# Loads by halves and held eight units back, and a reordered start and end, in an eight-core decoder block kernel

**Profile.** One profiled execution on the slowest core, in us unless ns is written; L12 is line 12 of the kernel. 1 busy time (PEld: TensorE's weight loads), 2 busy tenths in 40 slices (PEclk: granted clock), 3 DMA queues, 4 the chain that ended last, 5 costly groups with the idle time before them and its releaser, 6 DMA issues.

```text
span 599.8 us, 8810 instructions; the slowest of 8 cores (584.7 to 599.8 us)
## 1 busy us (share of the span) xinstructions
PE 560.3 (93%) x3441; PEld 486.9 (81%) x3441; DVE 374.4 (62%) x610; ACT 280.8 (47%) x388; POOL 43.8 (7%) x93
## 2 busy tenths in 40 slices
PE   3968999999999999999899999999879999999994
PEld 2846769888778889788687788888879999999993
DVE  3767553424874548275949979982923377777774
ACT  5655652225531134076555682926503355444443
POOL 5150000000000000302000020002000000000000
PEclk9979899999999999999899999999979999999999
DMA  7734007413243315756632228995989999999900
GB/s 222 243 118 162 11 0 230 157 36 105 72 140 114 120 35 160 198 163 161 158 95 78 79 53 266 318 294 172 139 311 306 328 340 330 334 328 327 341 1 35
DMA packets 40094, 106.15 MB, mean 177 GB/s; under 512 B 9347, under 2 KB 14979, under 8 KB 40054
## 3 DMA queue, kind: packets, MB, share of 16 engines
q1 hardware_dynamic: 36662, 97.97, 49.8%
q0 software_dynamic: 3392, 7.62, 6.4%
HBM read 98.50 MB, written 0.52 MB: 165 GB/s over the span
## 4 chain that ended last, share of the span: by engine, by line
PE 73%; DMA 11%; DVE 7%; ACT 5%; issue 2%; SPq 0%; POOL 0%; DVEq 0%; ACTq 0%; POOLq 0%
PE ps L1413 27%; PE ps L1379 13%; PE ps L1380 13%; PE ps L1381 13%; DMA w_raw<-wts 5%; DMA x_T<-xT 2%; PE ps L1617 2%; DMA stack<-xc_lo 2%; DMA rest_i<-mixed 2%; PE ps L1612 1%; DVE conv L1140 1%; ACT w_hi L771 1%; DVE x_sq L1056 1%; DVE w_lo L1021 1%; ACT lw L940 1%
## 5 line engine op out<-in xcount | busy, mean ns | idle before, releaser
L1413 PEld LDWEIGHTS ps<-h,w_raw 128*128 128x128 f32 x768 | 89.2, 190 | 1.8
L1413 PE MATMUL ps<-h,w_raw 128*128 128x130 f32 x768 | 89.5, 274 | 0.0
L771 ACT ACTIVATE w_hi<-w_raw 128x1024 fp32r<-128x1024 f32 (+1 forms) x55 | 55.2, 1006 | 64.0 <-PE ps L1381 42.2
L1413 PEld LDWEIGHTS ps<-hw,w_raw 128*128 128x128 f32 x688 | 79.5, 190 | 2.2 <-DVE m_a L1239 0.7
L1413 PE MATMUL ps<-hw,w_raw 128*128 128x130 f32 x688 | 80.6, 275 | 0.7 <-DVE m_a L1239 0.5
L1021 DVE TENSOR_TENSOR w_lo<-w_raw,w_hi 128x1024 fp32r<-128x1024 f32 x47 | 57.3, 1224 | 34.9 <-ACT w_hi L771 34.8
L1379 PE MATMUL ps<-h,w_hi 128*128 128x512 f32 x176 | 71.1, 404 | 0.0
L1380 PE MATMUL ps<-h,w_hi 128*128 128x512 f32 x176 | 69.8, 397 | 0.0
L1381 PE MATMUL ps<-h,w_lo 128*128 128x512 f32 x176 | 69.5, 395 | 0.0
L1140 DVE SCALAR_TENSOR_TENSOR conv<-x_at,prm,conv 128x1023 f32<-128x1023 f32 (+2 forms) x33 | 42.3, 1282 | 4.9 <-ACT conv L862 4.1
L1379 PE MATMUL ps<-w_hi,h 128*128 128x512 f32 x72 | 30.6, 425 | 10.3 <-DVE w_lo L1021 10.3
(11 more groups left out here) (279 smaller groups left out, 1060.9 us busy)
## 6 DMA issues: line engine op xcount, KB each, us to landing
w_raw<-wts SPq DMA_DIRECT2D x158, 512.0 KB, 18.5
x_T<-xT SPq DMA_DIRECT2D x8, 513.0 KB, 15.6
w_raw<-xrow SPq DMA_DIRECT2D x7, 512.0 KB, 5.6
stack<-xc_hi POOLq DMA_DIRECT2D x16, 160.0 KB, 6.7
w_raw<-wts SPq DMA_DIRECT2D x11, 128.0 KB, 10.6
w_raw<-wts SPq DMA_DIRECT2D x32, 40.0 KB
stack<-xc_lo POOLq DMA_DIRECT2D x8, 160.0 KB, 8.6
rest_r<-mixed POOLq DMA_DIRECT2D x8, 160.0 KB, 3.8
```

The lines of the kernel that those rows point to most:

```text
L771: fn(hi, raw(v), ACT.Copy).then_inc(w_rounded, 1)
L1413: return mm(ps[:, bank, 0:W], raw(u)[:, at:at + P], x_part, start=start, stop=stop)
```

**Old kernel.**

| what | before |
| --- | --- |
| median time of 3 runs | 601.59 us |
| time of the profiled execution | 601.58 us |
| its span (slowest core, core 1) | 599.8 us |
| spans of the eight cores | 584.7 to 599.8 us |
| TensorE matmul busy (PE) | 560.3 us (93%) |
| VectorE busy (DVE) | 374.4 us (62%) |
| ScalarE busy (ACT) | 280.8 us (47%) |
| GpSimd busy (POOL) | 43.8 us (7%) |
| mean DMA rate, bytes | 177 GB/s, 106.15 MB |
| mean granted TensorE clock, core 1 | 0.978 |

**Task.**

```python
h = rms_norm(x, attn_norm)
q, k, v, g, f_low, x_lru, lru_gate, gate_a, gate_b = split(h @ w_in)
gk = log_sigmoid(f_low @ gla_wf2 + gla_bf2) / 16
o = gla_chunked(q, k, v, gk)                   # 4 heads, keys of 128, values of 256
y_a = (rms_norm(o, gla_onorm) * silu(g)) @ gla_wo
xc = causal_dwconv(x_lru, lru_conv_w, lru_conv_b)          # width 4, 1344 channels
hl = rg_lru(xc, lru_wa, lru_ba, lru_wx, lru_bx, lru_a_param)   # 8 blocks of 168
y_b = (hl * gelu(lru_gate)) @ lru_wo
x = x + (sigmoid(gate_a) * y_a + sigmoid(gate_b) * y_b) @ w_out
u_gate, u_val = split(causal_dwconv(rms_norm(x, ffn_norm) @ ffn_wup))   # width 3, 2 x 3072
x = x + (gelu(u_gate) * u_val) @ ffn_wdown
out = rms_norm(x, final_norm)
```

**Modification.** In the loading stage part 0 of x and the first key unit come as two halves each, with a split of their own, and the keys begin on five token tiles, the other two following later as pairs of steps (`p0` to `p7`); the loads of K2, K3 and the forget weights move up. `xp10` is taken in pieces of two parts of x for one half of the tokens, its results stay in PSUM until they are scaled, and both sums of squares use one bank. The root-mean-square factors by token column, which TensorE's narrow matmuls and a Newton step of their own gave, are now drawn out of the row form by VectorE (`rscol`). Two gate projections (`G0`, `G1`) move between the forget gates, which alternate between two banks.

In mixing, a load of a unit between `X` and `OUT` also waits until TensorE is at most eight units behind it, the loads of the last three LRU tiles' output weights (`YT`) are put in the list at the unit before their first use, and the copy of the own x columns is a step of GpSimd ahead of `move6`. In the feed-forward part `DN` lags four steps, its splits are made one step later, and the final norm works on two halves: squares, gain and scaling each by half, one scaled by ScalarE. Steps of banks, semaphores and memory places that only follow from this are left out below.

```diff
-POOL_ORDER = "stack0 stack1 rest0 move0 move1 stack2 stack3 stack4 move2 move3 stack5 move4 stack6 stack7 move5 move6 move7"
+POOL_ORDER = "stack0 stack1 rest0 move0 move1 stack2 stack3 stack4 move2 move3 stack5 move4 stack6 stack7 move5 xw0 move6 move7"
...
-LOAD_ORDER = "x0 K0 x1 x2 K1 x3 x4 xp10 x5 x6 x7"
-ACT_LOAD = "h0 w h1 q0 h2 w q1 h3 q2 h4 w h5 q3 h6 q4 h7 w q5 q6 q7 w"
-DVE_LOAD = "l0 w l1 l2 w a1 l3 a2 l4 w l5 a3 l6 a4 l7 w a5 a6 a7 w"
-PE_EARLY = """sum0 kr0 z0 kr1 z1 col z2 kr2 z3 kr3 z4 kr4 z5 kr5 z6 later s0 s1 p0 s2 s3 p1 s4 G0 p2 p3 s5 Q0 Q1 s6 Q2 Q3 KW0 KW1
-KW2 KW3 G1 G2"""
-ACT_EARLY = """xe1 consts seed1 xe0 f1 seed0 zabs0 zln0 gr0 f0 zabs1 zln1 gr1 zabs2 zln2 colseed zabs3 zln3 gr2 gr3 zabs4 zln4
-zabs5 gr4 zln5 zabs6 gr5 zln6 lr e0 e1 kr0 gr6 kr1 e2 e3 e4 kr2 kr3 e5 kr4 kr5 e6 kr6 w zwabs0 zwabs1 w"""
-DVE_EARLY = """ms1 wflo newton1 scale1 ms0 flo1 newton0 zmin0 gsub0 scale0 glo0 zmin1 flo0 gsub1 zmin2 colms glo1 gsub2 zmin3
-colnewton gsub3 glo2 glo3 zmin4 gsub4 zmin5 glo4 gsub5 glo5 zmin6 llo kt0 kt1 gsub6 glo6 klo0 kt2 klo1 klo2 kt3 kt4
-out klo3 kt5 klo4 klo5 out out kt6 klo6 out out out out out out w out out zwmin0 zwmin1 w"""
+LOAD_ORDER = "xb0 Ka0 K0 x0 x1 K1 x2 x3 x4 xp10 x5 x6 x7 K2 K3 wf0"
+ACT_LOAD = "hb0 w wa0 h0 h1 q0 w h2 q1 q2 h3 w h4 h5 q3 h6 q4 h7 q5 q6 q7 w w"
+DVE_LOAD = "lb0 wa0 w l0 l1 l2 w a1 a2 l3 w l4 l5 a3 l6 l7 a4 a5 a6 a7 w w"
+PE_EARLY = """kf0 kf1 kf2 kf3 xa0 xa1 xa2 xa3 xb0 xb1 xb2 sum1 xb3 sum0 kr0 kr1 kr2 z0 G0 z1 z2 G1 z3 kr3 z4 kr4 p0 p1 z5 z6 p2
+p3 later s0 s1 s2 p4 p5 p6 s3 s4 p7 s5 s6 G2 Q0 Q1 Q2 KW0 KW1 KW2 KW3 Q3"""
+ACT_EARLY = """consts seed1 seed0 f1 f0 zabs0 zln0 zabs1 zabs2 zln1 gr0 gr1 zabs3 zabs4 zln2 zln3 zln4 gr2 zabs5 gr3 zln5 zabs6
+gr4 gr5 zln6 lr e0 e1 e2 kr0 kr1 gr6 e3 e4 e5 kr2 kr3 kr4 kr5 e6 kr6 w w zwabs0 zwabs1"""
+DVE_EARLY = """ms1 wflo ms0 newton1 newton0 scale1 scale0 flo1 flo0 zmin0 out zmin1 gsub0 gsub1 out zmin2 glo0 glo1 rscol zmin3
+gsub2 zmin4 gsub3 gsub4 zmin5 glo2 gsub5 glo3 glo4 glo5 zmin6 llo kt0 kt1 kt2 gsub6 klo0 glo6 kt3 kt4 klo1 kt5
+klo2 klo3 out out kt6 klo4 out out out w out out out out zwmin0 klo5 w klo6 zwmin1"""
...
-FFN_LAG = 3
+FFN_LAG = 4
 STACKS = 2
+LOADS_AHEAD = 8
 EARLY_A = [s for s in EARLY if s[0] in OWN_STEPS]
-WORK = [("xp", 10)] + [("K", n) for n in range(4)] + EARLY_A + [("X", n) for n in range(PRE)] + [("V", k) for k in range(KD)]
+EARLY_DONE = {("p", 6): [("K", 0), ("K", 1)], ("p", 7): [("K", 2), ("K", 3)]}
+WORK = [("xp", 10)] + [u for s in EARLY for u in EARLY_DONE.get(s, [s] if s in EARLY_A else [])] + [("X", n) for n in range(PRE)] + [("V", k) for k in range(KD)]
 DONE_AT = {("YF", YA_COLS): [("YB", YB_FIRST)],
            ("YE", 0): [("YT", n) for n in range(YA_COLS // 2)] + [("YB", n) for n in range(YB_FIRST + 1, LT)]}
...
     if u == U["X", 0]:
         return u - 0.5
-    if WORK[u][0] == "YT" and ("YT", EARLY_T) in PLAN:
-        return U[next(p for p in PLAN[PLAN.index(("YT", EARLY_T)):] if p in U)] - 0.5
+    if WORK[u][0] == "YT":
+        return U[next(p for p in PLAN[PLAN.index(("YT", EARLY_T))::-1] if p in U)] + 0.5
     return u
-LOADS = [U[s] for s in LOAD_ORDER if s in U] + [U["K", 2], U["K", 3]]
+LOADS = [U[s] for s in LOAD_ORDER if s in U]
 LOADS += sorted((u for u in range(NU) if u not in LOADS), key=lambda u: (taken_at(u), u))
...
                     sp.wait_ge(unit_done, RAW_SLOTS[SLOT[u]][1] + 1)
+                if X_END < taken_at(u) < U["OUT", 0]:
+                    sp.wait_ge(unit_done, int(taken_at(u)) + 1 - LOADS_AHEAD)
...
+                    cols = K0["second"] if (name, n) == ("K", 0) else slice(0, S)
+                    sp.dma_start(dst[:, cols], src[:, cols]).then_inc(loaded, 16)
+            for name, n in LOAD_ORDER:
+                if name == "xb":
+                    sp.dma_start(x_T[:, 0, X0["late"]], xT[0][:, X0["late"]]).then_inc(x0_late_loaded, 16)
+                elif name == "x":
+                    toks = X0["early"] if n == 0 else slice(0, TW)
+                    sp.dma_start(x_T[:, n, toks], xT[n][:, toks]).then_inc(x_loaded[n], 16)
+                elif name == "Ka":
+                    cols = K0["first"]
+                    sp.dma_start(w_raw[SLOT[U["K", 0]]][:, cols], wts[STREAM["K", 0]][:, cols]).then_inc(k0_first_loaded, 16)
+                elif name == "wf":
+                    sp.wait_ge(wf_zeroed, 1)
+                    for at in (0, 32, 64):
+                        sp.dma_start(wf[at:at + RANK + 1, :], wf2[:, :]).then_inc(wf_loaded, 16)
                 else:
-                    load(U[step])
-            sp.wait_ge(wf_zeroed, 1)
-            for at in (0, 32, 64):
-                sp.dma_start(wf[at:at + RANK + 1, :], wf2[:, :]).then_inc(wf_loaded, 16)
+                    load(U[name, n])
             for u in LOADS:
                 if WORK[u] not in LOAD_ORDER:
                     load(u)
             for half in range(2):
                 cols = slice(half * HALF, (half + 1) * HALF)
-                sp.wait_ge(y_scaled, half + 1)
+                sp.wait_ge(*((y_scaled, 1) if half else (y_gained, 3)))
                 sp.dma_start(out[:, cols], y_sq[:, cols]).then_inc(out_saved, 16)
             sp.wait_ge(out_saved, 32)
...
+            for k in range(1, KD):
                 pool.wait_ge(x_loaded[k], 16)
+            pool.wait_ge(x_added, KD - 1)
             nc.gpsimd.tensor_tensor(hw[:, :, :], x_T[:, :, W0:TW],
                                     prm[:, A_NORM:A_NORM + KD].unsqueeze(2).broadcast_to([P, KD, W]), ALU.mult).then_inc(hw_ready, 1)
...
+                elif name == "xw":
+                    pool.wait_ge(unit_done, U["xp", XP_LAST] + 1)
+                    pool.dma_start(xw[:, :, :], xT[:, :, W0:TW].rearrange("k p t -> p k t")).then_inc(xw_loaded, 16)
+                    pool.dma_start(gain_row[:, :], final_norm.partition_broadcast(P)).then_inc(gain_loaded, 16)
                 else:
                     move_mixed(n)
-            pool.wait_ge(unit_done, U["xp", XP_LAST] + 1)
-            pool.dma_start(xw[:, :, :], xT[:, :, W0:TW].rearrange("k p t -> p k t")).then_inc(xw_loaded, 16)
-            pool.dma_start(gain_row[:, :], final_norm.partition_broadcast(P)).then_inc(gain_loaded, 16)
         @block.scalar
         def _(act):
...
                     prepare()
+                elif name == "wa":
+                    act.wait_ge(k0_first_loaded, 16)
+                    cols = K0["first"]
+                    fn(w_split[0][0][:, cols], w_raw[SLOT[U["K", 0]]][:, cols], ACT.Copy).then_inc(k0_first_rounded, 1)
+                elif name == "hb":
+                    act.wait_ge(x0_late_loaded, 16)
+                    toks = X0["late"]
+                    fn(h[:, 0, 0, toks], x_T[:, 0, toks], ACT.Identity, scale=col(A_NORM)).then_inc(xg_rounded, 1)
                 elif name == "h":
                     act.wait_ge(x_loaded[n], 16)
-                    fn(h[:, 0, n, :], x_T[:, n, :], ACT.Identity, scale=col(A_NORM + n)).then_inc(xg_rounded, 1)
+                    toks = X0["early"] if n == 0 else slice(0, TW)
+                    fn(h[:, 0, n, toks], x_T[:, n, toks], ACT.Identity, scale=col(A_NORM + n)).then_inc(xg_rounded, 1)
                 elif name == "q":
...
                 act.wait_ge(hid_ready, j + 1)
-                if j >= 3:
-                    act.wait_ge(unit_done, U["DN", j - 3] + 1)
-                fn(hid_hi[j % 3][:, :], hid[j % 2][:, :], ACT.Copy).then_inc(hid_rounded, 1)
+                if j >= FFN_LAG:
+                    act.wait_ge(unit_done, U["DN", j - FFN_LAG] + 1)
+                fn(hid_hi[j % FFN_LAG][:, :], hid[j % 2][:, :], ACT.Copy).then_inc(hid_rounded, 1)
             def gelu(j):
                 act.wait_ge(u_conv, 2 * j + 1)
...
+                if j >= FT:
+                    need(U["DN", j - 2], 0)
                 if j >= 2:
                     round_hid(j - 2)
                 if 1 <= j <= FT:
                     gelu(j - 1)
                 if j < FT:
                     newest(uv[j % 2][:, :], j, 1)
-                if j >= 2:
-                    need(U["DN", j - 2], 1)
+                if 2 <= j < FT:
+                    need(U["DN", j - 2], 0)
             nc.scalar.preload_act_table_set("natural_log_exp_and_others")
-            act.wait_ge(unit_done, NU)
-            fn(y_sq[:, :], banks(6), ACT.Square, accum_out=yss[:, 0:1]).then_inc(y_squared, 1)
+            for half in range(2):
+                act.wait_ge(*((unit_done, NU) if half else (y_first_done, 1)))
+                fn(x2_sq[:, 4 * half:4 * half + 4, 0:P], ps[:, 6 + half, :].rearrange("p (a b) -> p a b", b=P), ACT.Square,
+                   accum_out=yss[:, 4 * half:4 * half + 1]).then_inc(y_squared, 1)
             rsqrt_seed(yss[:, 2:3], yss[:, 1:2], "y")
+            act.wait_ge(rs_ready["y"], 1)
+            act.wait_ge(y_gained, 2)
+            fn(y_sq[:, HALF:], y_sq[:, HALF:], ACT.Identity, scale=yss[:, 2:3]).then_inc(y_scaled, 1)
         @block.vector
...
```

(135 more changed lines are left out.)

**Estimate beforehand.** The prediction took TensorE, busy 560.3 of 599.8 us, as the bound. Its terms, 6 + 2 - 1 + 5 + 1 + 1 + 3 = 17 us, less 3 us, led to a forecast of 587.5 us, range 580 to 598.

**Outcome.** The kernel now needs 3.3% less time.

The kernel after takes 579.55 to 582.41 us, against 599.87 to 601.59 us of the kernel before on the same chip; the ratio is 0.9668, 95% interval [0.9615, 0.9722], so it is 3.3% faster, some 20 us. The median of the first four timed runs, 587.94 us, holds two runs in which two cores of one die ran at a clock near 0.95, and such runs are left out of the ratios and of all times given here. The profiled execution took 579.75 us; its slowest core, core 3, has a span of 578.0 us, beside 599.8 us before.

What follows compares the result with a forecast made beforehand.

Steps and rivals of the forecast that it cites:

- a deduction of 3 us: Whole kernel: 3 us taken off the 17 us sum, as some gain is lost where another engine or core ends last.
- A start 3 us earlier by half first pieces: Loading stage: halved first pieces bring TensorE's start, at 10.3 us, forward by about 3 us.
- A gap of 4.9 us filled, with 2 us of slow clock: Loading stage: leftover work fills most of TensorE's 4.9 us wait for x's squares; about 2 us of slow clock come back.
- 6 + 2 - 1: Loading stage: 6 us from earlier start and filled gap, 2 us of clock, less 1 us for column factors.
- the last term: Loading stage: the minus 1 us for column factors, which cost VectorE several passes amid the forget gates.
- One microsecond lost to the column factors: Loading stage: column factors cost VectorE several passes amid the forget gates, an estimated loss of 1 us.
- Output weights 5 us and clock 1 us: Late mixing: loads in order of use remove about 5 us of TensorE's wait and some 1 us of slow clock.
- One microsecond for holding the loads: Mixing: holding loads at eight units leaves queues free for small transfers between GpSimd's steps, a gain of 1 us.
- The danger named in the forecast: Mixing: held loads get 14.4 us to land, need 18.82; three or four places wait 4.4 us each, about 606 us.
- 3 us at the end: End: the 1.6 us wait for the last hidden low part goes; overlap by halves gives about 1.5 us more.

**Why the prediction was right, and where not.**

**The main cause.** The kernel became 3.3% faster by two causes of about the same size. The first is that the weights of late mixing, above all the output weights of the last LRU tiles, are no longer late. Two edits do it, the place of these weights in the list of loads and the early copy of the own x columns and the gain row. These two alone on the kernel before took it to 0.9775 of its time, and with either of them undone in the changed kernel it took 589.1 or 591.4 us instead of 580 to 582. The second cause is TensorE's order in the loading stage, where products that are ready stand ahead of the forget gates: with two gates moved forward again the kernel took 588.4 us. With all changes of mixing undone, the new loading stage and end alone gave 2.0%.

**The total** was forecast at 587.5 us within 580 to 598, with a 60% chance of over 2%; the ratio gives about 582, near the fast end of that range. The sum of the terms, 17 us, was nearer than the 14 us left after a deduction of 3 us for what other engines or cores might take back. Against a gain of some 20 us that deduction had no ground, but the sum itself holds terms that were wrong both ways, as follows.

**A start 3 us earlier by half first pieces: failed.** TensorE began 1.0 us earlier in the median of eight cores (11.2 to 10.2 us). I halved the compute and the transfer, but the 256 KB of the first weights still took 5.5 us to land on the slowest core, where 512 KB before had taken about 6 us (issued at 1.73, rounded from 7.91 us on). Other loads of x and weights are issued within the next microseconds; that they share the engines with it is my reading, which no run tests. And ScalarE's list has the second weight half ahead of the first:

```profile
8.21 0.63 ACT L799 ACTIVATE w_hi<-w_raw 128x512 fp32r<-128x512 f32 x1 [3.34 <-DMA w_raw<-wts]
8.74 0.61 ACT L829 ACTIVATE w_hi<-w_raw 128x512 fp32r<-128x512 f32 x1
```

The half that TensorE needs is rounded at 8.74, behind 3.34 us of waiting for the one that it does not need yet. It was issued at 1.73 us and had landed at about 7.2 us, so an estimate of what the swap could give at the start is 1.5 us on this core; it was not tried.

**A gap of 4.9 us filled, with 2 us of slow clock: right size by luck, wrong place.** The wait of TensorE for the sums of the squares of x, 4.9 us, stood only on the slowest core; the others waited 0 to 1.6 us for them. What all eight had was a wait of 2.0 us for the forget rows, about 2 us of narrow column sums, and a clock of 0.50 to 0.67 in the next window of 5 us. The loading stage was forecast to gain 7 us (6 + 2 - 1) and gained 6.8 in the median of the cores, 10.7 between the slowest ones. That 7 and 6.8 agree is luck, since the early start, the place of the gap and the sign of the last term were wrong.

**One microsecond lost to the column factors: failed in sign.** Drawing the root-mean-square factors by token column out of their row form took VectorE 3.2 us, but no wait of TensorE for them shows, and the narrow matmuls that they replace had held TensorE for about 2 us. I read a cost on an engine that was busy 7.64 of 10 us (50 to 60 us of the kernel before) and did not look at what left the engine that bounds. This change was not undone alone, so its own worth is not shown.

**Output weights 5 us and clock 1 us: the cause right, the size short, one partner missed.** The stretch from the key-times-x products to the output projection gave 7.0 us in the median and 9.3 between the slowest cores. The forecast took it for an effect of order alone. The row from 425 to 440 us of the kernel before, with the DMA engines 0.86 busy at 175 GB/s, said otherwise, as the same engines moved 333 GB/s in that window of the kernel after. There GpSimd's queue, with the own x columns (520 KB) and the gain row (512 KB), took 45.9% of the engines' time for 0.81 MB, and SyncE's 39.1% for 1.80 MB of weights. The move of this copy was in the diff, and I gave it no price, though undone alone it costs 8 us by the ratios and 11 us by the times (the kernel before was some 2 us slower when it was timed beside that run).

**One microsecond for holding the loads: none.** Without the hold of mixing's loads to eight units ahead the kernel took 580.7 us, the same as with it. The hold took away waits of 1.0 to 1.4 us behind the small transfers on five cores, and with it three cores waited 1.6 to 2.2 us for weights. The danger named in the forecast, three or four waits of 4.4 us by held loads and some 606 us, so came only in this small measure.

**3 us at the end: 1.9.** The wait of 1.6 us for the low part of the last hidden tile of the feed-forward part went as forecast. From the last matmul to the end it is 5.9 us instead of 6.3: squaring by halves takes half a pass off the path, but the chain of small square-root steps and the 3 us from the store's issue to the end stay as they were. I had put 1.5 us on the halves.

**What to carry to other kernels.**

Rank loads by when their reader comes, and give every large transfer that nobody awaits for tens of microseconds a place where no needed one is in flight; look for it in windows where the DMA engines are busy at a low rate, and ask there how much of their time each queue takes and for how many bytes. On an engine bound by its own list, put what is ready ahead of what must wait, even at the price of starting the long chain later. Price each wait of TensorE with the slower clock behind it: here 5.1 us of standing, with a granted clock of 0.51 behind it, cost 7.8 us. And compare cores: a gap on the slowest one may be its own.

**What the hardware showed that I had not expected.**

SyncE's issue itself slows when the queues are loaded. The same eight transfers of weight pieces took 10.2 to 14.8 us to issue on the eight cores of the kernel before and 4.6 to 6.9 us in the changed kernel; with the x columns and the gain row late again on GpSimd's queue beside them it was 7.4 to 15.6 us. So a crowded stretch delays not only the transfers in flight but all loads behind them in the list.

With two forget gates moved forward again TensorE waited 5.1 us, and behind the wait the granted clock was 0.51, its lower level of 1.2 GHz, and 0.81 in the next 5 us. Matmuls of 512 columns started 0.43 us apart at the lower level and 0.23 us apart at full clock. The Trainium skill, "TensorE: Matmul & The Clock Gate", section "Part 1: The HAM clock gate (the "warmup" mystery)", has these two levels, 1.2 and 2.4 GHz; the trace agrees. With all eight cores in dense matmuls the mean granted clock of the eight was 0.993 to 0.999 in the profiled execution of the kernel after.
